# Dilated attention in a decoder layer: dilation-16 scores of both halves in one product, units closed one batch earlier, and small work moved around it

**Profile.** One profiled execution on the slowest core, in us unless ns is written; L12 is line 12 of the kernel. 1 busy time (PEld: TensorE's weight loads), 2 busy tenths in 40 slices (PEclk: granted clock), 3 DMA queues, 4 the chain that ended last, 5 costly groups with the idle time before them and its releaser, 6 DMA issues.

```text
span 1742.6 us, 32182 instructions; the slowest of 8 cores (1723.8 to 1742.6 us)
## 1 busy us (share of the span) xinstructions
PE 1604.4 (92%) x11952; PEld 1098.1 (63%) x11952; DVE 678.5 (39%) x1374; ACT 535.0 (31%) x1022; POOL 71.7 (4%) x142
## 2 busy tenths in 40 slices
PE   4899999999788998867999999999999999999994
PEld 1546565566577886744676666666666666666663
DVE  2213321236543356456300454235532454235157
ACT  3123321121465456555554112221122111221221
POOL 2000000201101000000000000000000000000000
PEclk9999999999889999988999999999999999999997
DMA  9954386995899334789364433424243443424245
GB/s 212 170 181 150 136 183 152 201 205 94 144 218 171 98 98 123 155 195 244 86 111 90 92 73 74 91 56 98 49 97 62 85 79 68 97 50 97 92 127 170
DMA packets 103527, 216.58 MB, mean 124 GB/s; under 512 B 10832, under 2 KB 77264, under 8 KB 98896
## 3 DMA queue, kind: packets, MB, share of 16 engines
q0 software_dynamic: 18064, 112.18, 35.5%
q1 hardware_dynamic: 85312, 102.34, 20.1%
HBM read 283.23 MB, written 41.33 MB: 186 GB/s over the span
## 4 chain that ended last, share of the span: by engine, by line
PE 80%; DMA 9%; DVE 5%; ACT 2%; issue 2%; SPq 1%; DVEq 0%; POOL 0%; ACTq 0%; POOLq 0%
PE bank L1056 26%; PE bank L1087 21%; PE bank L886 6%; PE bank L693 6%; PE bank L680 5%; PE bank L1101 4%; PE bank L775 3%; DMA x<-xp 3%; PE bank L758 2%; PE bank L665 2%; DMA x_scr<-Y 2%; DMA wall<-w_in_l 2%; DMA xr<-xm_r 1%; SPq L2139 1%; DMA vbufB<-v_scr 1%
## 5 line engine op out<-in xcount | busy, mean ns | idle before, releaser
L1056 PE MATMUL bank<-mixed,w 128*128 128x384 bf16 (+1 forms) x3072 | 450.0, 308 | 0.0
L1056 PEld LDWEIGHTS bank<-mixed,w 128*128 128x128 bf16 x3072 | 299.1, 97 | 146.3
L1087 PE MATMUL bank<-hid,w 128*128 128x384 bf16 (+1 forms) x2496 | 364.7, 308 | 0.0
L1087 PEld LDWEIGHTS bank<-hid,w 128*128 128x128 bf16 x2496 | 243.1, 97 | 119.5
L1884 DVE TENSOR_TENSOR YA<-YA,bank 128x384 f32<-128x384 f32 (+1 forms) x288 | 138.5, 509 | 436.3 <-PE bank L1087 427.0
L1506 ACT ACTIVATE rl<-bank 128x384 f32<-128x384 f32 (+1 forms) x192 | 87.8, 457 | 573.3 <-PE bank L1056 573.3
L1884 DVE TENSOR_TENSOR YB<-YB,bank 128x384 f32<-128x384 f32 (+1 forms) x288 | 138.4, 509 | 28.8 <-PE bank L1087 19.5
L680 PE MATMUL bank<-hT,wall 128*128 128x384 bf16 (+2 forms) x832 | 130.0, 316 | 16.0 <-DVE hT L1569 9.7
L886 PE MATMUL bank<-mixed,wo 128*128 128x256 bf16 (+1 forms) x1024 | 120.9, 278 | 3.1 <-DVE mixed L1742 3.1
L693 PE MATMUL bank<-wall,hT 128*128 128x512 bf16 x544 | 122.3, 387 | 0.0
L680 PEld LDWEIGHTS bank<-hT,wall 128*128 128x128 bf16 x832 | 82.5, 100 | 61.3 <-issue 26.7
(11 more groups left out here) (156 smaller groups left out, 1211.2 us busy)
## 6 DMA issues: line engine op xcount, KB each, us to landing
w<-w_ff_l POOLq DMA_DIRECT2D x29, 2048.0 KB, 13.1
wall<-w_in_l POOLq DMA_DIRECT2D x32, 512.0 KB, 20.3
x_scr<-Y SPq DMA_DIRECT2D x24, 512.0 KB, 6.8
wo<-w_out_l POOLq DMA_DIRECT2D x16, 512.0 KB, 14.8
x<-xp SPq DMA_DIRECT2D x8, 768.0 KB, 10.3
x<-xm SPq DMA_DIRECT2D x8, 768.0 KB, 8.0
xr<-xm_r SPq DMA_DIRECT2D x12, 512.0 KB, 5.4
xr<-x_scr SPq DMA_DIRECT2D x12, 512.0 KB, 6.8
```

Of the source, the lines that this page charges most:

```text
L1056: m = pe.matmul(out=bk[:, 0:hi - lo], lhsT=w[:, ft, c, :], rhs=self.mixed[:, c, lo:hi], start=(c == 0), stop=(c == 15))
L1087: m = pe.matmul(out=bk[:, 0:hi - lo], lhsT=self.w2[k % 4][:, cc, dc * 128:(dc + 1) * 128], rhs=self.hid[j % 3][:, cc, lo:hi], start=(cc == ...
```

**Old kernel.**

| what | value |
|---|---|
| times of three runs | 1858.34, 1744.83, 1966.51 us |
| profiled execution: its time, its span | 1743.65 us, 1742.6 us |
| spans of the eight cores | 1723.8 to 1742.6 us |
| TensorE busy over the span; granted clock, mean | 1604.4 us (92%); 0.971 |
| last pooling map on TensorE | 12 products from 448.24 us, 2.60 us |
| first scores of the attention | 452.28 us |
| last sum of the attention, first product of the output projection | near 543.4 us, 546.72 us |
| 499 to 509 us: TensorE, ScalarE, VectorE busy | 9.57, 8.22, 6.32 of 10 us |

**Task.**

```python
def trunk_layer(x, pos, pool_prev, k_past, v_past, mem_k, mem_v, wl):
    h = rmsnorm(x, g_mix_pre)
    proj = jnp.einsum('ntd,de->nte', h, w_in)      # pool 1024 | q 1024 | k 1024 | v 1024
    ...
    pool_out, pool_state = pool_mix(u, pool_prev, pos, w_pool, pool_scale)
    if k_past is None:
        attn = dilated_attention_prompt(q, k, v)
    else:
        attn = dilated_attention_sample(q, k, v, k_past, v_past)
    mixed = jnp.concatenate([pool_out, attn.astype(x.dtype).reshape(n, t, ATTN_WIDTH)], axis=-1)
    x = x + rmsnorm(jnp.einsum('nte,ed->ntd', mixed, w_out), g_mix_post)
    x = x + rmsnorm(memory_attention(rmsnorm(x, g_mem_pre), mem_k, mem_v, w_xq, w_xo), g_mem_post)
    hf = jnp.square(jax.nn.relu(jnp.einsum('ntd,df->ntf', rmsnorm(x, g_ffn_pre), w_ff1)))
    x = x + rmsnorm(jnp.einsum('ntf,fd->ntd', hf, w_ff2), g_ffn_post)
    return x, pool_state, new_k, new_v
```

**Modification.**

- The dilation-16 batches of both halves of a head are joined: a product of scores covers 32 queries of each half (64 columns), and two batches (`both`) stand in the first unit of the head in place of one in each. A head has still ten batches, six in the first unit and four in the second. They write outputs and sums into the banks of both units, so the first of them waits until the unit before is closed. The sums of a head's dilation-16 part become eight products of 128 columns, where two of 512 stood.
- A unit is closed four batches behind its last, on VectorE behind the mask of that batch.
- The last pooling map stands behind the attention, in free banks; the output projection takes the chunks of `mixed` from the third on, and no longer waits for the last unit as a whole.
- The product of `prod` follows the second sample's scores.
- The store of `spT` is one transfer of all 16 rows, and it and that of `upo` are issued behind the loads of `vbufB`. The loads of `wxo` are issued last.

```diff
-        self.add_map(0)
...
-        smm = []; pvs = []
-        for r16 in range(16):
-            r4, j = r16 % 4, r16 // 4
-            cols = lambda t, r4=r4, j=j: t[:, 128 * r4 + j:128 * r4 + 128:4]
-            smm.append((cols, kT[:, h, r16:2048:16], by_r(qh)[:, r4, 128 * hf + j:128 * hf + 128:4]))
-            pvs.append((vb[:, 21 + r16, hc], cols, cols(ob)))
-        out.append(dict(smm=smm, pvs=pvs, mask=self.mk("by16")[:, 128 * hf:128 * hf + 128].unsqueeze(1).to_broadcast([128, 4, 128]), inner=128,
-                        den=den[:, :], sums=[lambda p: p[:, :]]))
+        both = []
+        for jp in range(2):
+            smm = []; pvs = []; obs = [self.bank[4], self.bank[5]]; sums = []
+            for jj in range(2):
+                for r4 in range(4):
+                    j = 2 * jp + jj
+                    r16 = 4 * j + r4
+                    col = 256 * jj + 32 * r4
+                    two = lambda t, col=col: t[:, :].rearrange("p (j f c) -> p j f c", j=2, f=2)[:, col // 256, :, col % 256:col % 256 + 32]
+                    one = [lambda t, col=col, f=f: t[:, col + 128 * f:col + 128 * f + 32] for f in range(2)]
+                    smm.append((two, kT[:, h, r16:2048:16], by_r(qh)[:, r4, j:256:4].rearrange("p (f c) -> p f c", f=2)))
+                    for f in range(2):
+                        pvs.append((vb[:, 21 + r16, hc], one[f], obs[f][:, 128 * r4 + j:128 * r4 + 128:4]))
+            for f in range(2):
+                for jj in range(2):
+                    j = 2 * jp + jj
+                    sums.append((self.bank[6 + f][:, :].rearrange("p (r m j) -> p r m j", r=4, j=4)[:, :, :, j],
+                                 lambda p, jj=jj, f=f: p[:, 256 * jj + 128 * f:256 * jj + 128 * f + 128].rearrange("p (r m) -> p r m", r=4)))
+            both.append(dict(smm=smm, pvs=pvs, mask=self.mk("by16").unsqueeze(1).to_broadcast([128, 2, 256]), inner=256, den=None, sums=sums))
+        if hf == 0:
+            out = out + both
         for i, b in enumerate(out):
-            b.update(unit=unit, h=h, hf=hf, q0=q0, ob=4 + unit % 2, db=6 + unit % 2, first=(i == 0), last=(i == 4))
+            b.update(unit=unit, h=h, hf=hf, q0=q0, ob=4 + unit % 2, db=6 + unit % 2, first=(i == 0 and hf == 0), last=(i == len(out) - 1), by16=(i >= 4))
...
+    M0_BANK = (0, 1, 2, 3, 4, 6)
+
+    def pe_map0(self):
+
+        pe = self.nc.tensor
+        pe.wait_ge(*self.win(0, "s"))
+        pe.wait_ge(*self.win(1, "s"))
+        pe.wait_ge(*self.exp(len(self.batches) - 1))
+        for idx in range(6):
+            gi, et = idx // 2, idx % 2
+            lo, hi = GROUPS[gi]
+            bk = self.bank[self.M0_BANK[idx]]
+            if idx == 4:
+                pe.wait_ge(*self.att(14))
+            for cc in range(2):
+                m = pe.matmul(out=bk[:, 0:hi - lo], lhsT=self.wpool[:, cc * 256 + et * 128:cc * 256 + (et + 1) * 128],
+                              rhs=self.pooled[0][:, cc, lo:hi], start=(cc == 0), stop=(cc == 1))
+            m.then_inc(self.m0m.up(idx), 1)
...
-        if s == 0:
+        if s == 1:
             pe.wait_ge(*self.sdv("prod"))
...
+        if B["by16"] and not self.batches[b - 1]["by16"] and unit:
+            pe.wait_ge(*self.att(unit - 1))
         pe.wait_ge(*self.msk(b))
+        other = B["by16"] and not self.batches[b - 1]["by16"]
         for k, (vl, pcols, ocols) in enumerate(B["pvs"]):
-            pe.matmul(out=ocols, lhsT=vl, rhs=pcols(p), start=(B["first"] and k == 0), stop=False, skip_group_check=True)
-        for j, part in enumerate(B["sums"]):
-            m = pe.matmul(out=B["den"], lhsT=self.cb("ones"), rhs=part(p), start=(B["first"] and j == 0), stop=B["last"], skip_group_check=True)
+            pe.matmul(out=ocols, lhsT=vl, rhs=pcols(p), start=(B["first"] and k == 0) or (other and k == 1), stop=False, skip_group_check=True)
+        if B["by16"]:
+            for j, (den, part) in enumerate(B["sums"]):
+                m = pe.matmul(out=den, lhsT=self.cb("ones"), rhs=part(p), start=(other and j == 2), stop=False, skip_group_check=True)
+        else:
+            for j, part in enumerate(B["sums"]):
+                m = pe.matmul(out=B["den"], lhsT=self.cb("ones"), rhs=part(p), start=(B["first"] and j == 0 and B["hf"] == 0), stop=(B["last"] and j == 1), skip_group_check=True)
         m.then_inc(self.pv.up(b), 1)
...
-        pe.wait_ge(*self.evD(self.UP - 1))
+        for u in range(self.UP - 6, self.UP):
+            pe.wait_ge(*(self.evA(u) if self.owner[u] == "A" else self.evD(u)))
...
+        self.pe_map0()
...
+            if dc < 6:
+                b = 2 + self.unit["WO", g, dc] % 6
+                if b in (5, 7):
+                    pe.wait_ge(*self.att(15))
+                else:
+                    pe.wait_ge(*self.m0l(self.M0_BANK.index(b)))
             pe.wait_ge(*self.d_wo[dc]())
-        for c in range(16):
-            m = pe.matmul(out=bk[:, 0:hi - lo], lhsT=self.wo[dc][:, c * 128:(c + 1) * 128], rhs=self.mixed[:, c, lo:hi], start=(c == 0), stop=(c == 15))
+        for k in range(16):
+            c = (k + 2) % 16
+            if g == 0 and dc == 0 and c == 0:
+                pe.wait_ge(*self.m0l(1))
+            m = pe.matmul(out=bk[:, 0:hi - lo], lhsT=self.wo[dc][:, c * 128:(c + 1) * 128], rhs=self.mixed[:, c, lo:hi], start=(k == 0), stop=(k == 15))
...
-        pe.wait_ge(*self.exp(len(self.batches) - 1))
-        pe.wait_ge(*self.att(15))
+        pe.wait_ge(*self.att(14))
...
-        for b in range(nb + 5):
-            e = b - 5
+        for b in range(nb + 4):
+            e = b - 4
...
+    def dve_map0(self, which):
+        dve = self.nc.vector
+        for idx in which:
+            gi, et = idx // 2, idx % 2
+            lo, hi = GROUPS[gi]
+            dve.wait_ge(*self.m0m(idx))
+            dve.tensor_scalar(out=self.mixed[:, et, lo:hi], in0=self.bank[self.M0_BANK[idx]][:, 0:hi - lo], scalar1=self.cf("pscale")[:, et:et + 1], scalar2=None,
+                              op0=ALU.mult).then_inc(self.m0l.up(idx), 1)
...
-        for b in range(nb + 5):
-            e = b - 5
-            if 0 <= e < nb and self.batches[e]["last"]:
-                B = self.batches[e]
-                unit = B["unit"]
-                dve.wait_ge(*self.rcp(unit))
-                if B["hf"] == 0:
-                    dve.wait_ge(*self.smm(b))
-                dve.tensor_tensor(out=self.mixed[:, 8 + B["h"], B["q0"]:B["q0"] + 512].rearrange("p (m r) -> p m r", r=4),
-                                  in0=self.bank[B["ob"]][:, :].rearrange("p (r m) -> p m r", r=4), in1=self.rden[unit % 2][:, :].rearrange("p (r m) -> p m r", r=4),
-                                  op=ALU.mult).then_inc(self.att.up(unit), 1)
+        for b in range(nb + 4):
             if b < nb:
                 B = self.batches[b]
                 pv_ = self.pT[b % 4][:, :].rearrange("p (a b) -> p a b", b=B["inner"])
...
                     dve.wait_ge(*self.d_mk())
                 dve.wait_ge(*self.exp(b))
                 dve.tensor_tensor(out=pv_, in0=pv_, in1=B["mask"], op=ALU.mult).then_inc(self.msk.up(b), 1)
+            e = b - 4
+            if 0 <= e < nb and self.batches[e]["last"]:
+                B = self.batches[e]
+                unit = B["unit"]
+                if unit < 15:
+                    dve.wait_ge(*self.rcp(unit))
+                else:
+                    self.dve_map0(range(2))
+                    dve.wait_ge(*self.rcp(unit))
+                if B["hf"] == 0:
+                    dve.wait_ge(*self.smm(e + 4))
+                dve.tensor_tensor(out=self.mixed[:, 8 + B["h"], B["q0"]:B["q0"] + 512].rearrange("p (m r) -> p m r", r=4),
+                                  in0=self.bank[B["ob"]][:, :].rearrange("p (r m) -> p m r", r=4), in1=self.rden[unit % 2][:, :].rearrange("p (r m) -> p m r", r=4),
+                                  op=ALU.mult).then_inc(self.att.up(unit), 1)
+        self.dve_map0(range(2, 6))
...
-        g.wait_ge(*self.pv(last[7]))
-        g.wait_ge(*self.d_po(4))
-        for i in range(4):
-            g.dma_start(out=self.wxo[i][:, :, :, :].rearrange("p d c j -> p (d c j)"), in_=self.w_xo_l[i]).then_inc(self.d_xo.up(i), 16)
         g.wait_ge(*self.pv(last[11]))
         for dc in range(4, 10):
             self.load_wo(dc)
         g.wait_ge(*self.pv(last[15]))
         for dc in range(10, 16):
             self.load_wo(dc)
+        g.wait_ge(*self.m0m(5))
+        g.wait_ge(*self.d_po(1))
+        for i in range(4):
+            g.dma_start(out=self.wxo[i][:, :, :, :].rearrange("p d c j -> p (d c j)"), in_=self.w_xo_l[i]).then_inc(self.d_xo.up(i), 16)
...
-        self.sp_pool()
...
-        for s in range(4):
-            sp.dma_start(out=self.o_pools[:, :, s, :], in_=self.spT[:, :, s, 1:16]).then_inc(self.d_po.up(s), 16)
-        sp.dma_start(out=self.o_pool, in_=self.upo[:, :, :].rearrange("p c k -> p (c k)")).then_inc(self.d_po.up(4), 16)
 ```

(24 more changed lines are left out.)

**Effect.** New time over old: 0.9872, so faster.

The change made the kernel faster by 1.3%: the ratio to the kernel before is 0.9872 (95% interval 0.9854 to 0.9890), about 22 us. Runs after took 1723.49, 1719.04 and 1724.36 us, against 1744.83 and 1746.59 us before. A fourth run after of 1961.39 us, like those of 1858.34 and 1966.51 us before, fell into the chip's disturbed state, in which the cores of a die get a lower clock, and is left out. The profiled execution took 1723.49 us, its slowest core (now core 4) 1722.5 us.

A forecast was written before the change was run, and what follows sets the result against it. TensorE was taken to set the pace, busy 9.57 of 10 us, with the largest hole in a transfer. Gains of 14 + 6 + 3.5 + 5 + 2 = 30.5 us from 1743.65 gave 1713 us, range 1701 to 1729.

The forecast's parts named there:

- Loads first: Loads of `vbufB` issued near 445 us instead of 466: removes TensorE's 11.5 us wait and half clock behind it, 14 us.
- The samples' product one chunk later: Moving the samples' product removes a 4.3 us wait and half of the 3 us at 0.52 clock behind it: 6 us.
- Last map behind the attention: First scores start near 445 us instead of 452.28, but the second batch waits for VectorE's `kept` copies: 3.5 us.
- Joined dilation-16 scores with earlier closing: 16 score products of each head where 32 stood; ScalarE and earlier closing may eat some: 5 of possible 7.8 us.
- The map as filling at the end of the attention: Map fills part of a 3.1 us wait; the output product still needs VectorE's last copies: 2 us.
- The way to slower: Earlier closing puts logarithm, exponential and multiply in front of TensorE for each of 16 units: 36 us, about 1750 us.

**Why the prediction came out too large.**

It forecast 30.5 us, to 1713 us. The time itself came inside its range, but the gain is 22 to 23 us (ratios 0.9872 and 0.9866).

**The main cause of the gain** is a queue and not TensorE's work. Four stores of the samples' pooling state, in pieces of 15 numbers, held the SyncE queue ahead of the loads of the second value buffer. Bringing these loads forward, with the store in one transfer, gave a ratio of 0.9923, 13.5 us, with nothing else changed; and it is what lets the rest count. Which of the two, the order or the single transfer, would do alone was not run. Moving the samples' product and the last pooling map alone shortens the stretch up to the first attention sum by 12.3 us on the median core, but the waits for values grow from 5.7 to 15.8 us in the mean, and the ratio is only 0.9968, 5.6 us. All of these together gave 0.9837, 28.6 us, 9.5 us more than the two apart (13.5 + 5.6). These three runs were on one chip, where the kernel before took 1756 us; the 22 to 23 us of the whole change were measured beside kernels before of 1746 and 1747 us.

- **Loads first, 14 us (a wait of 11.5 us for values and the half clock behind it): held.** Alone it measured 13.5 us (interval 10.5 to 16.3). The row it was read from was the slowest core's; other cores waited 0 to 12.1 us. On the median core the attention became only 7.0 us shorter, and idle time at TensorE's own issue, which the prediction did not have, shrank too (9.8 to 5.4 us on the worst core). So the close agreement is in part luck.
- **The samples' product one chunk later, 6 us: right, a little small.** From first to last, the pooling products went from 76.0 to 68.8 us, 7.2 us. The wait of 4.3 us and the half clock behind it both went.
- **Last map behind the attention, 3.5 us: right, small.** From the last pooling product to the first sum of the attention it went from 11.2 to 6.1 us, 5.1 us. The wait for VectorE's copies of the samples' outputs that it named is there, 2.7 us.
- **Joined dilation-16 scores with earlier closing, 5 us: this step failed.** Without them the change had a ratio of 0.9837; with them 0.9872 and 0.9866 in two measurements, not on that chip. They bring no gain that these runs show; on the median core they cost the attention 1.0 to 1.7 us. How much of the difference between 28.6 us and 22 to 23 is the chip's is open. The change with closing five batches behind, on the chip of the 28.6 us, points to most of it: it measured 0.9862 there with an attention 3.6 to 4.3 us longer than the whole change's, from which an estimate for the whole change on that chip is 0.984, about 28 us.

  The missing 5 us are a trade of work for waits. Without its waits for masks and its idle time at the own issue, the attention takes 75.4 us in the mean of the cores without the joined batches, and 71.8 and 72.2 us with them. But these two kinds grew from 5.1 to 9.7 and 9.3 us.

  The work shrank by less than the 7.8 us that the prediction saw as possible. The scores of a head's dilation-16 part take 1.04 us (16 products of 64 columns) where they took 1.95 (32 of 32 columns). But the joined sums write every fourth element and take 0.44 us where as many adjacent columns take 0.22, so eight of them give back 0.44 us per head. Of the 0.47 us that remain, the steady pace shows 0.17 us (9.51 to 9.34 us for a head).

  TensorE now waits for masks 5.7 us in the mean, where it waited 3.5. In the steady heads these are two waits, 0.41 and 0.47 us: closing four batches behind puts a logarithm and an exponential in front of the exponential that TensorE needs, and a multiply in front of a mask. It can't be closed later: five behind, TensorE waited 1.5 to 1.8 us in each head for the closing, and the attention took 85.7 us to 82.1.

  Idle times at TensorE's own issue were 4.0 us in the mean with the joined batches, and 1.6 without; with half as many products for the joined sums they were 0.9. That the joined batches cause them isn't shown.
- **The map as filling at the end of the attention, 2 us: right in size, by another path.** From the last sum to the output projection it is 3.3 us, 3.4 before: the map's 1.9 us fill a wait, but the output projection still needs VectorE's last copies, as the prediction said of that stretch. The gain comes behind it. The projection starts at full clock, where it was 0.50, and the first product of the cross-attention stands 60.7 us behind its first, 62.7 before. In the change that only brought the loads forward it is 62.4.
- **The way to slower, 36 us from 16 closings in front of TensorE: did not occur.** Their share is in the waits for masks, 2.2 us more.

The sum without the joined batches was 25.5 us and measured 28.6, on the chip of the single runs; with them 30.5, and measured 22 to 23 elsewhere. The failed step is thus the 5 us for the joined batches, which brought nothing.

The Trainium skill, PSUM — Partial Sum Buffer, Specifications (TRN2), says that "any non-contiguous AP slows matmuls significantly"; the sums at twice the time agree. The word "any" goes further than these rows: the outputs of dilation 1, written in runs of 32 neighbouring columns, take 0.22 us for 512 columns like adjacent ones.

Counted into the forecast, the strided sums would have taken 3.5 us, 0.44 for each of eight heads, from the 7.8 us that were possible.

**What to carry to other kernels.**

Ahead of an in-order queue of loads, look for stores in small pieces: here four of them held it for 16 to 18 us, and until that hole was closed, what made the engine arrive earlier was mostly given back as a longer wait. When scores or products are joined to save weight loads, count the sums and outputs they force into strided places, and the buffers they tie together: here half the saving went into the first, and the second fixed the closing of a unit at a place where it delays the next exponential and the next mask.

**What the runs showed of the hardware.**

- A product that writes every fourth element of a bank costs by the column, twice the time: 512 such columns took 0.44 us in four products of 128 and the same, about 0.4 us, in two of 256 before the next work started; 512 adjacent ones take 0.22 us.
- Stores in pieces of 60 bytes hold the queue that issues them: the first two of four took 0.65 us, the third 4.79 to 5.20, the fourth 10.16 to 11.85. In one transfer of 2048 bytes for each partition (512 numbers, one row more for each sample) it took 1.98 us to issue. In both traces the queue's next work started only when the stores were through. The Trainium skill, DMA: Bandwidth & Descriptors, Specifications, puts the least size for full rate at 512 B; the packets under 512 B fell by 4144.
- TensorE stood still for up to 6.2 us on some cores before the change, in waits for which the profile shows no releaser. On the slowest core after, it stopped at 506.90 us for 2.91 us, between two products of one sum:

```profile
506.63 0.27 PE L902 MATMUL bank<-pT,cbt 128*128 128x256 bf16 x1
509.81 0.28 PE L902 MATMUL bank<-pT,cbt 128*128 128x256 bf16 x1 [2.91 <-issue]
```

  Around it, from 503 to 512 us, the software queue of the weight loads took all the DMA engines' time, and one packet of the instruction queue was moved:

```profile
q0 software_dynamic: 352, 1.31, 100.3%
q8 instruction: 1, 0.02, 1.0%
```

  The Trainium skill, Runtime: NRT & Kernel Launch, Instruction fetch mechanics, says that each engine's instructions arrive in blocks of 16 KiB over the sequencer's own DMA queue, and that this is mostly hidden. The packet has that size; that the stop is a late block is inferred from the two rows and not shown, and if so, it was not hidden here.
